# Recurrent stage: memory attention in other PSUM banks, SiLU by Tanh, first logarithms beside the query roots, last norm inside the output projection

## The diff under test

The memory attention's two units use different PSUM banks for logits (4, 5 and 6, 7 instead of 4, 5 for both), for the transposed probabilities (3, 6 instead of 6, 5) and for the product with the values (7 and 2 instead of 7 for both). SiLU is computed as t(1 + tanh t) with t = x/2: VectorE's scaling of the slot has a factor 0.5, ScalarE does Tanh instead of Silu, and VectorE has one more operation for each of six pairs. The logarithm of the first pair's forget gates is taken between the logarithm and the exponential of the memory queries' norm, one slot earlier. The last head's sums go to bank 6 and its norm to bank 7, and the norm's product is issued after the output projection's first two tiles; two copies of the gated heads are placed later.

```diff
@@ -159,10 +159,17 @@
     MIX_STEPS = [6, 8, 9, 11, 12, 13, 15, 16, 18, 19, 21, 22, 24, 25, 26]
     V_SLOTS = {4: 0, 5: 2, 10: 4, 11: 6, 14: 8}
     MEM_UNITS = [("mem", j, j * P) for j in range(2)]
+
+    def unit_banks(kind, k):
+
+        if kind == "mem":
+            return ((4, 5), (6, 7))[k], (3, 6), (7, 2)[k]
+        return (4, 5), (6, 5), 7
     FOX_UNITS = [("mem", j) for j in range(2)] + [("fox", j) for j in range(6)]
     OUT_ORDER = (6, 7, 0, 1, 2, 3, 4, 5)
     FOX_OUT_BANKS = (1, 0, 3, 1)
     HEADS = 6
+    LAST_NORM = ("norm", HEADS // 2 - 1, 0)
 
     def head_work(z):
 
@@ -170,7 +177,7 @@
         if z == 0:
             return [("turn", 0, 0)]
         if j == HEADS:
-            return [("sums", j - 1, 0), ("norm", HEADS // 2 - 1, 0)] if i == 0 else []
+            return [("sums", j - 1, 0), LAST_NORM] if i == 0 else []
         w = {0: [("decay", j, 0)], 1: [], 2: [("decay", j, 1), ("sums", j - 1, 0)], 3: [("scores", j, 0)],
              4: [("turn", j + 1, 0)], 5: [("scores", j, 1)]}[i]
         if j == HEADS - 1 and i >= 4:
@@ -180,6 +187,12 @@
         if i == 3 and j in (2, 4):
             w = w + [("norm", j // 2 - 1, 0)]
         return w
+
+    def sums_bank(hh):
+        return 6 if hh == HEADS - 1 else 3
+
+    def norm_bank(p):
+        return 7 if p == HEADS // 2 - 1 else 3
 
     def hgrn_order(s):
 
...
@@ -672,20 +685,20 @@
             def unit_steps(units, L, PT, queries, keys, values, ready):
 
 
-                turned = {}
+                turned, value_fill = {}, {}
                 u0 = n.u
 
                 def mid(k):
                     if k < len(units):
                         ready(k)
-                        for c in range(2):
-                            fill(4 + c)
+                        for c, b in enumerate(unit_banks(units[k][0], k)[0]):
+                            fill(b)
                             for a in range(TT):
                                 rows_ = slice(HD * c, HD * c + HD)
-                                last = mm(ps[:, 4 + c, a * SEQ:(a + 1) * SEQ],
+                                last = mm(ps[:, b, a * SEQ:(a + 1) * SEQ],
                                           queries(k)[rows_, (1 - a) * P:(2 - a) * P], keys(k)[rows_, :],
                                           start=True, stop=True)
-                            last.then_inc(filled[4 + c], 1)
+                            last.then_inc(filled[b], 1)
 
                 def end(k):
                     turn(k - 1, 0)
...
@@ -693,21 +706,23 @@
                         kind, j, v = units[k - 2]
                         for b, f in turned[k - 2]:
                             pe.wait_ge(drained[b], f)
-                        fill(7)
+                        bank = unit_banks(kind, k - 2)[2]
+                        fill(bank)
+                        value_fill[k - 2] = n.fill[bank]
                         for c in range(1 if kind == "diff" else 2):
                             m = P if kind == "diff" else HD
                             col = v + (0 if kind == "gqa" else m * c)
                             for t in range(TT):
-                                last = mm(ps[m * c:m * c + m, 7, 0:SEQ], values(k - 2)[:, t, col:col + m], PT[:, k % 2, c, t, :],
+                                last = mm(ps[m * c:m * c + m, bank, 0:SEQ], values(k - 2)[:, t, col:col + m], PT[:, k % 2, c, t, :],
                                           start=t == 0, stop=t == TT - 1)
-                        last.then_inc(filled[7], 1)
+                        last.then_inc(filled[bank], 1)
                     turn(k - 1, 1)
 
                 def turn(u, c):
                     if 0 <= u < len(units) and not (c and units[u][0] == "diff"):
                         if c == 0:
                             pe.wait_ge(p_ready, u0 + u + 1)
-                        b = (6, 5)[c]
+                        b = unit_banks(units[u][0], u)[1][c]
                         fill(b)
                         for t in range(TT):
                             for a in range(TT):
...
@@ -716,7 +731,7 @@
                         last.then_inc(filled[b], 1)
                         turned.setdefault(u, []).append((b, n.fill[b]))
 
-                return mid, end
+                return mid, end, value_fill
 
 
             for kind, *arg in PLAN:
...
@@ -922,9 +937,11 @@
 
                         def waits(k):
 
-                            if k == 6:
-                                pe.wait_ge(drained[7], n.fill[7])
-                            elif k < 6:
+                            if k >= 6:
+                                pe.wait_ge(drained[unit_banks("mem", k - 6)[2]], mem_fill[k - 6])
+                            else:
+                                if k == 0:
+                                    head(*LAST_NORM)
                                 pe.wait_ge(y_lo, DEPTH + k // 2 + 1)
 
                     if arg[0] == 3:
@@ -1021,22 +1038,26 @@
                         elif what == "sums":
 
                             pe.wait_ge(hs_ready, hh + 1)
-                            fill(3)
+                            b = sums_bank(hh)
+                            fill(b)
                             for t in range(TT):
                                 i_ = hnat[:, hh % 2, t, :]
-                                o = ps[:, 3, (t + 1) * P:(t + 2) * P]
+                                o = ps[:, b, (t + 1) * P:(t + 2) * P]
                                 mm(o[:, 0:HD], i_[0:HD], hdiag[0:HD, t, :], start=t == 0, stop=t == 0, skip_group_check=True)
                                 last = mm(o[:, HD:], i_, hrect[:, t, :], start=False, stop=t == 0, skip_group_check=True)
                                 if t:
                                     last = mm(o, hnat[:, hh % 2, 0, :], hcross[:, :], start=False, stop=True, skip_group_check=True)
-                            last.then_inc(filled[3], 1)
+                            last.then_inc(filled[b], 1)
                         else:
                             root = hroot if hh == 1 else sq[:, 6:8, :]
-                            fill(3)
-                            mm(ps[:, 3, :], one, root[:, :, :].rearrange("p a n -> p (a n)"), start=True, stop=True).then_inc(filled[3], 1)
+                            b = norm_bank(hh)
+                            if hh == HEADS // 2 - 1:
+                                pe.wait_ge(drained[sums_bank(HEADS - 1)], n.fill[sums_bank(HEADS - 1)])
+                            fill(b)
+                            mm(ps[:, b, :], one, root[:, :, :].rearrange("p a n -> p (a n)"), start=True, stop=True).then_inc(filled[b], 1)
 
                     q1 = n.q + 1
-                    mid, end = unit_steps(MEM_UNITS, Lh, PTh, lambda k: hqm[:, k, :], lambda k: memk[:, 0, k, :],
+                    mid, end, mem_fill = unit_steps(MEM_UNITS, Lh, PTh, lambda k: hqm[:, k, :], lambda k: memk[:, 0, k, :],
                                           lambda k: memv[:, 0], lambda k: pe.wait_ge(qn_done, q1))
 
                     def turn_at(s, p):
...
@@ -1260,19 +1282,20 @@
 
                 def mid(k):
                     if k < len(units):
-                        n.use(4)
-                        n.use(5)
-                        for c in range(2):
+                        banks = unit_banks(units[k][0], k)[0]
+                        for b in banks:
+                            n.use(b)
+                        for c, b in enumerate(banks):
                             if units[k][0] in ("mem", "gqa"):
                                 n.s += 1
                                 act_e.wait_ge(l_ready, n.s)
                             else:
-                                act_e.wait_ge(drained[4 + c], n.fill[4 + c])
+                                act_e.wait_ge(drained[b], n.fill[b])
                             if units[k][0] == "mem":
                                 for a in range(TT):
-                                    last = fn(L[:, k % 2, c, a, :], ps[:, 4 + c, a * SEQ:(a + 1) * SEQ], ACT.Exp, scale=SCALE,
+                                    last = fn(L[:, k % 2, c, a, :], ps[:, b, a * SEQ:(a + 1) * SEQ], ACT.Exp, scale=SCALE,
                                               bias=negm[:, k % 2, c, a:a + 1], accum_out=ssum[:, k % 2, c, a:a + 1])
-                                last.then_inc(drained[4 + c], 1)
+                                last.then_inc(drained[b], 1)
                                 continue
                             if units[k][0] == "gqa":
                                 fn(esnk[:, k % 2, c, :], esnk[:, k % 2, c, :], ACT.Exp)
...
@@ -1571,21 +1598,35 @@
                             mean_root()
                         for p in range(3):
                             turn_at(s, p)
-                            if s >= 11 and p == 0:
-                                y_upper(s - 11)
+                            if s == 12 and p == 1:
+                                y_upper(1)
```

(86 more changed lines are left out.)

## The program it belongs to

```python
proj = h @ w_in_a[l]                      # q | f | i | g (768 columns each) | qm (256)
f = lb[l] + (1.0 - lb[l]) * sigmoid(f_raw)
q = silu(q_raw)
o = hgrn2_recurrence(q, 1.0 - f, i_raw, log(f))      # 6 heads of 128
main = merge_heads(rms_norm_2(o, hgrn_o_gain[l])) * silu(g_raw)
mem_o = memory_attention(qm_raw, mem_n, w_mem_kv[l], mem_q_gain[l], mem_k_gain[l])
x = x + concatenate([main, mem_o], -1) @ w_out[l]

def memory_attention(...):                # 4 heads of 64: two units of two heads
    km = rms_norm_2(split_heads(kv[..., :256], 4), k_gain)
    qm = rms_norm_2(split_heads(qm_raw, 4), q_gain)
    p = softmax(einsum('bhqd,bhkd->bhqk', qm, km) * 64 ** -0.5)
    return merge_heads(einsum('bhqk,bhkd->bhqd', p, vm))
```

## Baseline

| | |
|---|---|
| median of three runs | 2359.04 us |
| profiled execution, its own time | 2360.0 us |
| span of its trace | 2358.2 us |
| TensorE busy in the span | 2311.3 us, 98% |
| VectorE, ScalarE busy in the span | 1704.3 us (72%), 1383.8 us (59%) |
| recurrent stage with its ends | about 1494 to 1650 us |
| TensorE, VectorE busy from 1560 to 1590 us | 29.72 us, 26.08 us of 30 |
| start of the first decay products of the second head | 1541.44 us |

### Its profile

One profiled execution on the slowest core, in us unless ns is written; L12 is line 12 of the kernel. 1 busy time (PEld: TensorE's weight loads), 2 busy tenths in 40 slices (PEclk: granted clock), 3 DMA queues, 4 the chain that ended last, 5 costly groups with the idle time before them and its releaser, 6 DMA issues. The chain is left out here.

```text
span 2358.2 us, 35998 instructions
## 1 busy us (share of the span) xinstructions
PE 2311.3 (98%) x14062; PEld 2007.4 (85%) x14062; DVE 1704.3 (72%) x2118; ACT 1383.8 (59%) x1683; POOL 70.4 (3%) x104
## 2 busy tenths in 40 slices
PE   7999999999999999999999999999999999999998
PEld 6888878888888888889888888887888888889887
DVE  6776778787667667877775876687876677677873
ACT  6554657566465455575754654676654665576652
POOL 3000112000000001000000000000000000000000
PEclk9999999999999999999999999999999999999999
DMA  6655655456555556445555555423565555644563
GB/s 209 202 182 192 185 156 166 168 179 192 182 190 184 194 181 188 146 155 186 182 192 183 188 182 195 134 88 103 186 193 184 186 177 184 215 134 143 181 193 125
DMA packets 344465, 411.89 MB, mean 175 GB/s; under 512 B 7716, under 2 KB 291574, under 8 KB 344224
## 3 DMA queue, kind: packets, MB, share of 16 engines
q1 hardware_dynamic: 339952, 399.30, 52.4%
q0 software_dynamic: 4176, 10.95, 1.6%
q10 hardware_dynamic: 224, 0.07, 0.0%
HBM read 409.08 MB, written 1.21 MB: 174 GB/s over the span
## 5 line engine op out<-in xcount | busy, mean ns | idle before, releaser
L563 PE MATMUL ps<-h,whi 128*128 128x512 f32 x3680 | 1164.3, 397 | 2.4 <-DVE fz L2363 2.0
L1735 DVE TENSOR_TENSOR wlo<-raw,whi 128x2048 fp32r<-128x2048 f32 x377 | 862.6, 2289 | 279.0 <-ACT whi L1180 277.8
L1180 ACT ACTIVATE whi<-raw 128x2048 fp32r<-128x2048 f32 x377 | 721.0, 1914 | 234.9 <-DMA raw<-in_ffn_w_down 159.1
L566 PEld LDWEIGHTS ps<-h,wlo 128*128 128x128 f32 x3680 | 690.3, 188 | 167.8
L566 PE MATMUL ps<-h,wlo 128*128 128x256 f32 x3680 | 728.1, 279 | 0.0
L563 PEld LDWEIGHTS ps<-h,whi 128*128 128x128 f32 x3680 | 558.9, 188 | 13.7 <-issue 12.2
L563 PE MATMUL ps<-act,whi 128*128 128x512 f32 x1408 | 442.8, 396 | 0.0
L1222 ACT ACTIVATE accT<-ps 128x512 f32<-128x512 f32 x252 | 149.7, 594 | 390.8 <-PE ps L566 390.3
L566 PEld LDWEIGHTS ps<-act,wlo 128*128 128x128 f32 x1408 | 264.4, 188 | 63.2
L566 PE MATMUL ps<-act,wlo 128*128 128x256 f32 x1408 | 279.9, 280 | 0.0
L1744 DVE TENSOR_TENSOR accT<-ps,accT 128x512 f32<-128x512 f32 x212 | 146.4, 691 | 184.6 <-ACT accT L1222 182.8
(11 more groups left out here) (369 smaller groups left out, 2168.6 us busy)
## 6 DMA issues: line engine op xcount, KB each, us to landing
raw<-in_ffn_w_gate SPq DMA_DIRECT2D x88, 1024.0 KB, 5.4
raw<-in_ffn_w_up SPq DMA_DIRECT2D x88, 1024.0 KB, 5.4
raw<-in_ffn_w_down SPq DMA_DIRECT2D x88, 1024.0 KB, 5.0
raw<-in_w_in SPq DMA_DIRECT2D x30, 1024.0 KB, 5.5
raw<-in_w_gate SPq DMA_DIRECT2D x24, 1024.0 KB, 5.1
raw<-in_w_in_a SPq DMA_DIRECT2D x13, 1024.0 KB, 5.3
raw<-in_w_branch SPq DMA_DIRECT2D x12, 1024.0 KB, 5.0
raw<-in_w_o SPq DMA_DIRECT2D x8, 1024.0 KB, 4.9
```

The costliest lines, as they stand in the source:

```text
L563: mm(dst, whi[:, r, col:col + P], rhs, start=first, stop=False, skip_group_check=True)
L566: return mm(dst[:, 0:SEQ], wlo[:, r, col:col + P], rhs[:, 0:SEQ], start=False, stop=last, skip_group_check=True)
L1180: fn(whi[:, gr % RING, :], raw[:, gr % RING, :], ACT.Copy).then_inc(hi_done, 1)
L1735: v.tensor_tensor(wlo[:, gr % RING, :], raw[:, gr % RING, :], whi[:, gr % RING, :].bitcast(F32), ALU.subtract)\
```

## Timing with the edit

Change in run time: -0.18%.

The changed kernel took 2355.82 us (median of 13 runs, 2354.47 to 2356.85), the kernel before beside it 2360.82 us (13 runs): a ratio of 0.9982 (95% interval 0.9974 to 0.9989), between 2.6 and 6.1 us less. The span of the changed kernel's trace is 2355.0 us; ScalarE is busy 1366.5 us instead of 1383.8, VectorE 1708.3 instead of 1704.3.

The account below looks back on a forecast made before the run. TensorE, 98% busy over the whole run, was taken to bound the kernel. Savings of 8.4 us, less 0.7 us for VectorE and 1.0 us at bank 2, net 6.7 us: 2352.5 us expected, range 2347 to 2358.

Parts of the forecast that it names:

- Tanh: Around the gates: most 1.28 us loads fall away, one of 1.3 us counted; added VectorE operations cost 0.7 us.
- The second unit's logits: Recurrent stage: their 1.8 us wait for the first unit's exponentials goes, and 1.7 us of low clock comes back.
- A decay product's 1.4 us for a copy out of a borrowed bank: Recurrent stage: a decay product's 1.4 us wait for a copy out of a borrowed bank should go.
- The transpose's 1.2 us for the mask product: Recurrent stage: a transpose's 1.2 us wait for the mask product should go.
- Bank 2: It holds the second unit's values; the next decays wait until the lower part frees it, 1.0 us lost.
- The norm inside the output: Output projection: its 1.0 us wait behind the last norm should go.
- VectorE falling behind: Between 1560 and 1590 us VectorE, stopping for Tanh, falls behind: about 2362 us; chance of slower 0.09.

## Afterwards

### Why the total came out near the forecast, and its terms did not

The change took the kernel from 2360.82 to 2355.82 us, 5.0 us less (ratio 0.9982, 0.9974 to 0.9989); the forecast was 6.7 us less, written as 2352.5 us (2359.04 less 6.7 is 2352.3; the 0.2 us change nothing). The main cause is Tanh: with Silu put back alone the changed kernel took 2359.09 us, 3.3 us more, and Tanh alone in the kernel before, with the two copies moved, gave 2357.80 us, 2.9 us less than the 2360.65 beside it (ratio 0.9987, 0.9978 to 0.9996). The early logarithms give another 1.5 us by medians (2357.35 us without them); the spread of the runs, about 2 us, leaves the size of that open. The other two parts, the banks and the moved norm, show no gain: 2355.84 and 2355.88 us with either undone.

- *Tanh, counted as one load of 1.3 us less 0.7 us for VectorE.* Mis-sized; it is worth about 3 us. A Silu among exponentials brought table loads of 1.28 us, one before it and mostly one after: the stage has 30 loads with Silu put back and 19 with Tanh. The forecast counted one, on the way from the last gate to the last head's decays, because ScalarE (busy 59% of the span) does not bound the stage. That one is there: from the start of the gate just ahead of the last head's second decays to their exponentials it took 1.94 us with Silu and 0.53 with Tanh. Left out were the loads at the first pair, where two stood ahead of the exponentials of the decays: these began at 1519.87 with Silu and at 1517.80 us with Tanh, and the stretch up to the first memory values took 21.8 instead of 19.9 us, with no clock lost in either.

  From the fifth head to the last sums the stage took 42.8 us before, 41.7 with Silu put back and 40.0 with Tanh; but in both kernels with Silu 1.7 us were lost there to a fallen clock, which in the changed kernel fell just behind that stretch, so the traces leave open how much of the gain lies at the gates. What the added VectorE operations (0.69 us each) cost is within the 3 us; no run shows it by itself.

  In the Trainium skill the page "ScalarE: Activation LUTs", section "Table sets: the hidden batching unit", puts exp and tanh in one set, so that one after the other takes a single load; the traces agree, with loads at the decays' exponentials falling from nine to four and at the gates from nine to three (the three are Sigmoid's). That page's section "What ACT_TABLE_LOAD costs" gives 2.66 us for a switch, a load and a drain; here 1.3 us passed from the end of one instruction to the start of the next, and the measurement decides.
- *The second unit's logits, 1.8 us and 1.7 us of low clock, credited to the new banks.* The wait went, but two parts of the change each remove it: with the former banks in the changed kernel it is 0.4 us and the time the same, and with the logarithms taken late but the new banks it is gone as well. The logarithms, taken one slot earlier, save ScalarE two loads, so that the memory's exponentials start 22.1 instead of 23.5 us into the stage and are nearly done when TensorE comes back. The forecast had no term for them. Nor is the wait of an engine the same as its worth: with Silu put back the logits do not wait either, and yet the stretch from the first exponential to the first memory values takes 21.8 us, as before; TensorE then waits 1.5 us for the decays' exponentials.
- *A decay product's 1.4 us for a copy out of a borrowed bank, credited to the new banks too.* It went, but not by the banks: with Tanh alone, in the former banks, it is 0.3 us.
- *The transpose's 1.2 us for the mask product.* Still there, 1.2 us. The first transpose of the unit has a bank of its own now, but the second shares bank 6 with the scores. A wait the forecast did not count went instead: the second unit's values no longer wait 2.25 us for bank 7.
- *Bank 2, which now takes the second unit's values ahead of the next head's decays, counted as 1.0 us of loss.* The mechanism was right and the size wrong: the decays waited 3.1 us, and the clock then lost 1.7 us. With each head's decays waiting only for that head's own fill of the bank, the kernel took 2351.72 us, 4.1 us less than the changed one. The 1.0 us was read as the distance between two times in the trace of before, 1541.44 and 1542.39 us; but there TensorE itself had just stood 2.25 us for bank 7. With that wait gone it comes to bank 2 the sooner, while VectorE still has its split and the scores ahead of the lower part. So the banks' gain and their price cancel.
- *The norm inside the output, 1.0 us.* The waits ahead of the output (0.75 and 1.03 us) did go. In their place the third output slot waits 2.7 us, since the splits of its weights stand behind the norm's chain on VectorE; with the norm ahead again this is 1.4 us and the 0.7 us return (the 1.03 us do not), and the time did not change.
- *VectorE falling behind, the way to a slower kernel.* It did not: between 1560 and 1590 us TensorE was busy 29.75 of 30 us with VectorE at 26.77.

The forecast came near by luck: a gain put too low (Tanh), one left out (the logarithms) and four put too high (logits, copy, transpose, norm) with a loss put too low offset each other.

### What to carry to other kernels

A table load counts where its chain leads, not by how busy ScalarE is: ask which exponential stands behind it, and who waits for that. When work is put into a shared buffer, see that later users wait for their own fill and not for the last one: which fill one wait named was worth 4.1 us here, nearly as much as the whole change. And a new wait is priced at the time its waiter will arrive once the other waits are gone, not at the time it arrives in the old trace.

### What the hardware showed unexpectedly

What a wait costs in clock differed from trace to trace. After the same wait of 3.1 us at the same place the granted clock was 0.74 over the next 6.0 us in the changed kernel (1.7 us lost in all), and 0.51, nearly all of it at the lower level of 1.2 GHz, over 7.0 us, from 1538 to 1545 us, in the kernel with the last norm issued ahead of the output again (3.4 us lost), whose program is the same up to there. Over the whole stage the traces lost between 1.7 and 8.5 us in this way.
